# Projections as plain fp32 matmuls, 64-token ones in two array halves, in a decoder block on 8 cores

### What is the reference?

```python
h = rmsnorm(x, norm_mix[layer])
z = jnp.einsum('bsd,de->bse', h, w_in[layer])          # q | k | v | p, 512 columns each
att = dilated_attention(q, k, v).reshape(b, s, D_ATTN) # 8 heads x 64, three dilations
pooled = pool_mixer(zp, w_pool[layer], pool_scale[layer])
mix = jnp.concatenate([att, pooled], axis=-1)
x = x + jnp.einsum('bse,ed->bsd', mix, w_out[layer])
hf = rmsnorm(x, norm_ffn[layer])
x = x + peer(hf, w_query[layer], sub_keys[layer], expert_u[layer], expert_v[layer])
return rmsnorm(x, norm_final)
...
# peer: for each of 8 heads the best 16 of 128 x 128 experts, then
act = jax.nn.gelu(a, approximate=False) * gt           # a = expert_u[it] . xt
return jnp.einsum('chk,chkd->cd', act, vsel)           # vsel = expert_v[it]
```

### What was edited?

- All projections use the plain fp32 data: `w_hi`, `w_lo`, `x_hi`, `x_lo` and all cuts on three engines are gone. VectorE multiplies x by the gain of the norm once (`xg`).
- Projections of the 64 own tokens go through `side_by_side`: even k-slices into the lower half of the array's columns, odd ones into the upper half. The 64 preceding tokens of the pooling input become 32 (`PREV`), in four quarters (`pooling_before`).
- Key weights and x come in 8 common lines (`kx`, 3.5 KB a partition each). The other 18 units go whole into a ring of eight; a unit is loaded when the one eight before it has been used.
- The gain of the second norm is multiplied behind the fold (`gain_col`), so o2g is gone; the pooling scale goes into the copy out, and the residual, constants and gains are laid out ready in DRAM.
- Twelve row buffers in place of eight. GpSimd's gathers have no cuts between them. Queries and key scores of slots 2 and 3 stand ahead of the group loop; picks of slots 1, 2, 3 behind groups 0, 6 and 13.

```diff
-U_K, U_Q, U_V, U_P, U_OUT, U_QUERY = 0, 2, 4, 6, 8, 12
...
+U_Q, U_V, U_P, U_OUT, U_QUERY = 0, 2, 4, 6, 10
...
-BUFS = 8
+RING = 8
...
+BUFS = 12
...
-QUERIES_BEHIND = {1: 2, 3: 3}
-PICKS_BEHIND = {3: 1, 8: 2, 13: 3}
+PICKS_BEHIND = {0: 1, 6: 2, 13: 3}
...
             def load_w(u):
-                if u in LATE:
-                    sp.wait_ge(o_done, PAIRS)
-                elif u >= RAW:
-                    sp.wait_ge(*cut_of(ring_step(u) - RAW))
...
+                if u >= RING:
+                    sp.wait_ge(w_used, u - RING + 1)
...
+                sp.dma_start(kx[:, k * LINE:(k + 1) * LINE], keys_x[k]).then_inc(kx_in[k], 16)
+            for u in range(UNITS):
+                load_w(u)
...
-            def cut_lo(u):
-                pool.wait_ge(w_hi_done, u - PIECED + 1)
-                pool.tensor_tensor(w_lo[:, u % RING], raw(u), w_hi[:, u % RING].bitcast(F32),
-                                   ALU.subtract).then_inc(pool_lo_done, 1)
...
-                    cut_lo(CUTS_BEFORE[j])
-                if LATE_BUF <= j < LATE_BUF + len(LATE):
-                    pool.wait_ge(*cut_of(LATE[j - LATE_BUF]))
...
-            def cut_hi(u):
-                act.wait_ge(*raw_of(u))
-                if u >= RING:
-                    act.wait_ge(w_used, u - RING + 1)
-                act.activation(w_hi[:, u % RING], raw(u), ACT.Copy).then_inc(w_hi_done, 1)
...
-            query_out(1)
-            query_folded_out(1)
-            cut_hi(18)
-            cut_hi(19)
+            for n in range(1, SLOTS):
+                query_out(n)
+                query_folded_out(n)
 
             def gate_exp(n):
...
-            def two(out, both, u, k4, start, stop, cols=slice(0, W)):
-                pe.matmul(out, both, w_hi[:, u % RING, k4, cols], start=start, stop=False)
-                return pe.matmul(out, both, w_lo[:, u % RING, k4, cols], start=False, stop=stop)
...
             def keys(k):
-                wh, wl = piece(w_hi, k), piece(w_lo, k)
-                passes = [(wh, x_hi, x_hi_done), (wh, x_lo, x_lo_done), (wl, x_hi, piece_lo_done)]
-                pe.wait_ge(piece_hi_done, k + 1)
-                for i, (w, m, ready) in enumerate(passes):
-                    pe.wait_ge(ready, k + 1)
-                    for c in range(PAIRS):
-                        last = pe.matmul(ps[:, c, 0:FRAME], w[:, c * P:(c + 1) * P], m[:, k],
-                                         start=k == 0 and i == 0, stop=k == KD - 1 and i == 2)
-                if k % KU == KU - 1:
-                    last.then_inc(w_used, 1)
+                pe.wait_ge(xg_done, k + 1)
+                for c in range(PAIRS):
+                    pe.matmul(ps[:, c, 0:FRAME], kx_w(k)[:, c * P:(c + 1) * P], xg[:, k], start=k == 0, stop=k == KD - 1)
...
+            def side_by_side(bank, tokens, u, k4, first, done, cols=slice(0, W)):
+
+                h = k4 % 2
+                return pe.matmul(ps[h * OWN:(h + 1) * OWN, bank, cols], tokens, unit(u)[:, k4, cols],
+                                 start=first and k4 < 2, stop=done and k4 >= 2)
...
-                last = two(ps[:, Q_BANK], q_hl[:, k], u, k % KU, k == 0, k == KD - 1)
+                last = side_by_side(Q_BANK, xg[:, k, own_cols], u, k % KU, k < KU, k >= KU)
...
-                    toks = slice(c * P, (c + 1) * P)
-                    wh, wl = w_hi[:, u % RING, k % KU], w_lo[:, u % RING, k % KU]
-                    out_c = ps[:, V_BANK[c]]
-                    pe.matmul(out_c, x_hi[:, k, toks], wh, start=k == 0, stop=False)
-                    pe.matmul(out_c, x_hi[:, k, toks], wl, start=False, stop=False)
-                    last = pe.matmul(out_c, x_lo[:, k, toks], wh, start=False, stop=k == KD - 1)
+                    last = pe.matmul(ps[:, V_BANK[c]], xg[:, k, c * P:(c + 1) * P], unit(u)[:, k % KU],
+                                     start=k == 0, stop=k == KD - 1)
...
-                pe.matmul(out_z, x_hi[:, k, toks], wh, start=k == 0, stop=False)
-                pe.matmul(out_z, x_hi[:, k, toks], wl, start=False, stop=False)
-                pe.matmul(out_z, x_lo[:, k, toks], wh, start=False, stop=k == KD - 1)
-                last = two(ps[:, Z_BANK[1]], z_hl[:, k], u, k % KU, k == 0, k == KD - 1)
-                if k % KU == KU - 1:
...
+                pe.matmul(ps[:, Z_BANK[0]], xg[:, k, near_cols], unit(u)[:, k % KU], start=k == 0, stop=k == KD - 1)
+
+            def pooling_before(half):
+                u = U_P + half
+                for k4 in range(KU):
+                    last = pe.matmul(ps[k4 * PREV:(k4 + 1) * PREV, Z_BANK[1]], xg[:, half * KU + k4, prev_cols],
+                                     unit(u)[:, k4], start=half == 0, stop=half == 1)
+                last.then_inc(w_used, 1)
...
-                            last = two(ps[:, bank, a:b], mix_hl[:, half * KU + k4], u, k4, half == 0 and k4 == 0,
-                                       half == 1 and k4 == KU - 1, slice(a, b))
+                            last = side_by_side(bank, mixT[:, half * KU + k4], u, k4, half == 0, half == 1, slice(a, b))
...
-                    pe.wait_ge(o2g_done, 1 if c == 0 else 2 + k4 // 2)
-                    last = pe.matmul(ps[:, HT_BANK + c, k4 * OWN:(k4 + 1) * OWN], o2g[:, c, k4 * P:(k4 + 1) * P],
+                    pe.wait_ge(o2_done, 1 if c == 0 else 2 + k4 // 2)
...
+                            pe.wait_ge(hT_out, k // KU + 1)
+                    last = side_by_side(QP_BANK + n % 2, hT[:, k], u, k % KU, k < KU, k >= KU)
...
             key_scores(1)
+            queries(2)
+            key_scores(2)
+            queries(3)
+            key_scores(3)
...
                     last.then_inc(v_used, 1)
-                if g in QUERIES_BEHIND:
-                    queries(QUERIES_BEHIND[g])
...
+                dve.wait_ge(kx_in[k], 32 if k == 0 else 16)
+                dve.tensor_scalar(xg[:, k], kx_x(k), vec_sb[:, k:k + 1], None, ALU.mult).then_inc(xg_done, 1)
...
 
                 dve.wait_ge(*((w_used, U_OUT + 3), (mix_part_done, 1), (w_used, U_OUT + 4))[n])
                 dve.tensor_tensor(o2[:, c, a:b], ps[:, bank, a:b], res[:, c, a:b], ALU.add).then_inc(o2_done, 1)
-                dve.wait_ge(o2_done, n + 1)
-                dve.tensor_tensor(o2g[:, c, a:b], o2[:, c, a:b], hf[:, c * W + a:c * W + b], ALU.mult).then_inc(o2g_done, 1)
             for b in range(2):
-                dve.wait_ge(hf_hi_done, b + 1)
-                dve.tensor_tensor(hf_hl[:, 4 * b:4 * b + 4, OWN:],
+                dve.wait_ge(hT_done, b + 1)
+                dve.tensor_tensor(hT[:, 4 * b:4 * b + 4],
                                   ps[:, HT_BANK + b, 0:4 * OWN].rearrange("p (k t) -> p k t", k=4),
-                                  hf_hl[:, 4 * b:4 * b + 4, 0:OWN].bitcast(F32), ALU.subtract).then_inc(hf_lo_done, 1)
-            cut_lo(15)
+                                  gain_col[:, 4 * b:4 * b + 4].unsqueeze(2).broadcast_to([P, 4, OWN]),
+                                  ALU.mult).then_inc(hT_out, 1)
```

429 lines of the change are left out of this document (151 added, 278 removed).

### What did one profiled run look like?

The page is one execution under the profiler, slowest core; times in us unless marked ns, Lnnn a source line. Parts: engine busy times, 40 slices in busy tenths (PEclk is TensorE's granted clock), DMA queues, the critical chain, the costliest instruction groups (busy, mean ns, idle before and its releaser), DMA issues.

```text
span 326.0 us, 2492 instructions; the slowest of 8 cores (318.2 to 326.0 us)
## 1 busy us (share of the span) xinstructions
PE 201.0 (62%) x789; PEld 107.9 (33%) x789; DVE 212.9 (65%) x471; ACT 91.7 (28%) x151; POOL 123.2 (38%) x98
## 2 busy tenths in 40 slices
PE   5979799599758800588483264506555744564654
PEld 4967577489656500154221011001101100110111
DVE  0679947834873899949986984698544545545552
ACT  3456455976422842010511200121000000000021
POOL 1767010000750699355065225314533452231820
PEclk9799999989957955599788569557855576556557
DMA  5898998999980599579969999999999999999980
GB/s 112 168 312 245 141 375 314 288 246 331 339 354 0 167 298 331 238 252 325 375 224 330 328 330 347 345 340 318 356 343 346 348 314 346 341 346 338 316 307 32
DMA packets 17884, 93.75 MB, mean 288 GB/s; under 512 B 2256, under 2 KB 3024, under 8 KB 8272
## 3 DMA queue, kind: packets, MB, share of 16 engines
q0 software_dynamic: 9792, 67.11, 60.4%
q1 hardware_dynamic: 7936, 26.36, 27.4%
q10 hardware_dynamic: 144, 0.13, 0.1%
HBM read 93.34 MB, written 0.26 MB: 287 GB/s over the span
## 4 chain that ended last, share of the span: by engine, by line
DMA 37%; PE 25%; DVE 24%; ACT 6%; issue 4%; SPq 2%; POOL 2%; POOLq 0%; DVEq 0%; ACTq 0%
DMA rows<-experts,idx 23%; PE ps L833 11%; DMA w_raw<-w_units 11%; DVE rows L1029 5%; PE ps L603 4%; PE ps L604 3%; DMA rows<-experts,half_idx 3%; DVE o2g L943 2%; DVE w_lo L868 2%; ACT w_hi L460 2%; DVE diag L1044 2%; DVE cand L972 1%; POOL rows L438 1%; SPq L338 1%; PE ps L797 1%
## 5 line engine op out<-in xcount | busy, mean ns | idle before, releaser
L833 PE MATMUL ps<-rows,diag 128*64 128x512 f32 x256 | 94.2, 882 | 98.7 <-DVE diag L1044 95.1
L1029 DVE CUSTOM_DVE_ANT_0 rows<-rows,hf 128x1024 f32<-128x1024 f32 x64 | 81.6, 1290 | 45.2 <-DMA rows<-experts,idx 44.5
L430 POOL DMA_INDIRECT rows<-experts,idx x60 | 68.0, 1134 | 113.3 <-PE ps L833 93.8
L833 PEld LDWEIGHTS ps<-rows,diag 128*64 128x64 f32 x256 | 21.4, 183 | 169.6 <-DVE diag L1044 138.6
L583 ACT ACTIVATE a_gelu<-a_dot,stat 128x2 f32<-128x2 f32 (+1 forms) x34 | 10.0, 295 | 142.9 <-DVE a_dot L1029 142.9
L408 POOL TENSOR_TENSOR w_lo<-w_raw,w_hi 128x2048 fp32r<-128x2048 f32 x3 | 15.2, 5093 | 37.0 <-ACT w_hi L460 37.0
L1044 DVE TENSOR_SCALAR diag<-fold,a_gelu,gates 128x64 f32<-128x64 f32 x64 | 17.9, 346 | 17.1 <-ACT a_gelu L583 15.1
L855 DVE TENSOR_TENSOR w_lo<-w_raw,w_hi 128x2048 fp32r<-128x2048 f32 x8 | 18.3, 2286 | 11.0 <-ACT w_hi L460 11.0
L868 DVE TENSOR_TENSOR w_lo<-w_raw,w_hi 128x512 fp32r<-128x512 f32 x24 | 21.0, 905 | 3.1 <-ACT w_hi L450 3.1
L460 ACT ACTIVATE w_hi<-w_raw 128x2048 fp32r<-128x2048 f32 x11 | 20.8, 1910 | 5.7 <-DMA w_raw<-w_units 5.7
L450 ACT ACTIVATE w_hi<-w_raw 128x512 fp32r<-128x512 f32 x24 | 14.1, 627 | 16.8 <-DMA w_raw<-w_units 16.6
(11 more groups left out here) (173 smaller groups left out, 313.1 us busy)
## 6 DMA issues: line engine op xcount, KB each, us to landing
w_raw<-w_units SPq DMA_DIRECT2D x11, 1024.0 KB, 9.2
w_raw<-w_units SPq DMA_DIRECT2D x24, 256.0 KB, 10.3
w_late<-w_units SPq DMA_DIRECT2D x3, 1024.0 KB, 12.3
x_sb<-xT SPq DMA_DIRECT2D x3, 384.0 KB, 12.4
skT<-sub_keysT SPq DMA_DIRECT2D x1, 1024.0 KB, 12.5
rows<-experts,idx POOLq DMA_INDIRECT x60, 16.0
...
```

What stands on the lines that cost most here:

```text
L430: pool.indirect_dma_start(rows[:, j % BUFS], None, experts, bass.IndirectOffsetOnAxis(ap=idx[:, j // TOPK, j % TOPK:j % TOPK + 1], axis=0) ...
L833: last = pe.matmul(ps[c * OWN:(c + 1) * OWN, 0], diag[:, g % DIAGS, i], rows[:, j % BUFS, D + c * W:D + (c + 1) * W], start=False, stop=j ...
L1029: dve.tensor_tensor_reduce(u, u, hf[:], 1.0, 0.0, ALU.mult, ALU.add, a_dot[:, j:j + 1]).then_inc(dots_done, 1)
```

### What were the times without the change?

| | us |
|---|---|
| median of 3 runs (328.81 to 330.36) | 330.18 |
| span of the profiled execution, core 5, the slowest | 326.0 |
| spans of the other cores | 318.2 to 325.9 |
| busy: TensorE / VectorE / GpSimd / ScalarE | 201.0 / 212.9 / 123.2 / 91.7 |
| DMA: moved, mean rate | 93.75 MB, 288 GB/s |

### What was expected?

TensorE was taken to bound the kernel up to T0, the full-rate gather behind it. T0 at 93.1, 203.6 us to the last landing and 11.35 us of tail gave 308.0, plus 4.2: 312 us, range 303 to 323.

### What happened to the run time?

The kernel now needs 6.4% less time.

| | before | after |
|---|---|---|
| median of the runs, us | 329.5 (4 runs, 328.6 to 330.4) | 308.2 (4 runs, 307.9 to 309.0) |
| ratio | | 0.936, 95% interval 0.933 to 0.939 |
| span of the profiled execution, us | 326.0 (core 5) | 305.8 (core 4) |
| T0, the first pick of experts, us | 105.06 | 91.50 |
| landing that the last sums wait for, us | 314.65 = T0 + 209.6 | 294.05 = T0 + 202.6 |

The kernel is faster by 21 us, 6.4%; 312 us had been forecast, within 303 to 323. Some executions, 21 of the 58 of the experiments, ran in a slower state, with a lower granted clock on some cores and 4 to 7% longer; all times in this document are of the others. T0 in the table is that of the slowest core; over the eight cores it lay at 98.0 to 107.6 us before (median 102.9) and lies at 87.8 to 91.6 us now (median 90.6).

What follows compares the result with a forecast made beforehand.

Steps and rivals of the forecast that it cites:

- The price of a matmul: Before T0: a full plain fp32 matmul or a pair of halves costs 0.87 us, upper bound 0.97 us.
- The switches: Up to T0: some 16 changes between full-width matmuls and halves or quarters, 0.11 us each, 1.8 us in all.
- The key stage: TensorE starts near 7.8 us, 20.9 us of key matmuls plus 2.0 us for the half clock, ending at 30.7.
- The stretch behind the output projection: Ahead of the fold: products with the gain, taken to be slowed by GpSimd, disappear; fold ends at 85.1, against 96.2.
- The gather: Behind T0: twelve buffers hide the moved queries; the last row lands at T0 + 203.6 instead of T0 + 209.6.
- rival C: Behind T0: the moved queries starve the gather, a hole of 3 to 10 us; 315 to 322 us, chance 0.14.
- its 5 us: Gather: 3 us for the slow start of issuing rows and 2 us for small holes, beside 198.6 us of transfer.
- what lies around the span: Outside the profiled span: 4.2 us added, from a median of 330.2 us and core 5's span of 326.0 us.
- A: Up to T0: the clock doesn't hold; at 0.81 the matmuls take 15 us more, 327 us, chance 0.08.
- B: Up to T0: late lines leave TensorE gaps, half clock; at mean 0.70 28 us more, 340 us, chance 0.06.
- D: Side-by-side projections up to T0: array halves don't overlap, some 19 us, time stays near 331 us, chance 0.03.
- E: Whole kernel: the gather runs with fewer holes and T0 is at 90 us; 303 to 307 us, chance 0.07.

Runs made afterwards that it cites:

- The fewer values: Changed kernel without k-slices 4, 5 and 6 of the values' projection, 9 matmuls of 512 columns fewer: 299.7 and 299.9 us against 308.2 us.
- the halves apart: Changed kernel with the first four k-slices of the own-token projections all in the lower array half, the last four in the upper: 316.5 to 317.3 us, ratio 0.963.

### Why the prediction came out as it did

**The bound and its shift held.** TensorE was to be the bound up to T0, the gather behind it. Its marks, predicted without the switches and measured on core 4: keys end 30.7 and 30.8, values 60.1 and 60.04, pooling input and weighted sums 72.8 and 73.2, output projection 82.6 and 83.2, fold 85.1 and 85.1, queries 88.6 and 88.7, T0 91.3 and 91.50. The fewer values show that the stage is paid one for one.

**The price of a matmul** held: 0.87 us, taken from the weighted sum of expert rows, was 0.86 from start to start in the values, and a pair of halves cost as much as one full matmul.

**The switches cost what they were priced at; the terms around them were too large by as much.** "0.11 us a switch [...] 1.8 us, and T0 = 93.1": T0 came at 91.50, the sum without them. Yet they are in the trace. TensorE on core 4:

```profile
68.16 1.02 PE L565 MATMUL ps<-w_raw,xg 128*128 128x512 f32 x2
69.02 0.83 PE L555 MATMUL ps<-pT,v_tok 128*128 128x128 f32 x6
69.69 1.02 PE L565 MATMUL ps<-w_raw,xg 128*128 128x512 f32 x2
70.64 1.06 PE L570 MATMUL ps<-w_raw,xg 128*32 128x512 f32 x8
71.64 1.60 PE L555 MATMUL ps<-pT,v_tok 128*128 128x128 f32 x12
73.08 1.90 PE L613 MATMUL ps<-att_sb,zp 128*128 128x64 f32 x16
```

A full-width matmul of the pooling input takes 0.86 us up to the next start where full width follows (68.16 to 69.02), and 0.95 where quarters follow (69.69 to 70.64). The quarters take 1.00 us, not 0.86, and twelve records of a weighted sum behind them 1.44, not twice the 0.67 of six. That is 0.33 us for two changes. Fourteen changes without a wait stand between the keys and the end of the first queries; counted in this way they add 2.0 us. What was too large is the rest: 50 matmuls or pairs at 0.87 rather than 0.858 us (0.6 us), 0.5 us for the sum with the residual, though the fold starts where the projection ends, 0.5 us of small waits that did not come, and 0.3 us in small terms. Two errors of the same size met: T0 came at the sum without switches by luck, and 1.6 us below the forecast. The drain that the Trainium skill names at a change of tiling mode (TensorEngine Tiling (Array Packing), Key Properties) agrees with these rows; at 0.20 us a change it had been priced a little high. The single gap of the earlier trace rows was thin evidence: the kernel before shows the same 0.34 us at 32.63 us, between two full-width matmuls of q.

**The key stage was right in its end and wrong inside.** It began at 6.86, not 7.8, and took 23.96 us, not 22.9. The slow start, which I had priced at 2.0 us, was 3.05 us here, against the 20.91 us of two other cores.

**The stretch behind the output projection** held (to 96.2 before, 85.1 now), and so did the guess that GpSimd's cuts were behind it, but "slowed" was the wrong word: each product waits until the running cut has ended.

**The gather.** The first weighted sum came at T0 + 24.9 (predicted: diag near T0 + 25), the thirteenth row was issued at T0 + 27.1 (27), no dip at T0 + 40, the landing at T0 + 202.6 (203.6). That is core 4; on cores 0 to 3, where ScalarE copied the queries of slot 2 some 3 us later, the first sum started at T0 + 29.2 to 31.2, on the way to the T0 + 34 of rival C, and the twelve buffers hid that too. The rate is 334 GB/s over the long stretch, 343 in a short one. The total held, its place didn't: "The holes show in rows 2: 277 GB/s from 105 to 134 us", but the first 29 us behind T0 moved no more in the changed kernel (278 GB/s). What went were holes in the 42 us behind them (276 GB/s, now 345). The prediction had no term for these; its 5 us, of which 4 were used, are about what the first 29 us lose.

**The size.** 18 us had been split into 12 and 6; the spans give 20.2 = 13.6 from T0 and 7.0 up to the landing, less 0.4 of tail. Against 312 us the result is 3.8 us lower: 1.6 from T0, 1.0 from the landing, 1.7 from what lies around the span (I took 4.2 us from a median and another run's span; the profiled run of the changed kernel has 308.3 - 305.8 = 2.5), less 0.4 of tail. The term for what lies around the span was an avoidable error: median and profiled run are different executions.

**The rivals.** A and B: from 14 to 86 us the grant is 1.00 on all eight cores, with TensorE busy for 71.5 to 72.0 of the 72 us. The limiter that the Trainium skill names (TensorE: Matmul & The Clock Gate, the HAM clock gate) didn't come in. The slow start of the key stage, 1.7 to 3.05 us on six of the eight cores, is all that there was of B. C is real but covered: it needs eight buffers to appear. D fell to the halves apart. E's 303 to 307 us was missed by 1.2.
